# First conditioning sums shared between TensorE and VectorE, squares added and rows normalised on VectorE, tokens loaded first

## The chip, the cores and the metric

One Trainium2 chip, all 8 cores, one launch. Each core runs the same program; a core holds 256 of the 2048 tokens as its own at the end, and works through all of them in the recurrent part. The metric is the device time in microseconds of the slowest core.

## What is computed

One layer of a streaming encoder. A conditioning vector c gives six vectors of 1024 numbers each; the first two shift and scale the normalised tokens ahead of one wide projection. This is the part that matters here:

```python
def rmsnorm(x, w):
    xf = x.astype(jnp.float32)
    y = xf * lax.rsqrt(jnp.mean(xf * xf, axis=-1, keepdims=True) + NORM_EPS)
    return (y * w.astype(jnp.float32)).astype(x.dtype)

def modulate(h, shift, scale):
    return h * (1.0 + scale[:, None, :]) + shift[:, None, :]
...
        mod = jax.nn.silu(c) @ ada_w[l] + ada_b[l]
        shift_a, scale_a, gate_a, shift_m, scale_m, gate_m = jnp.split(mod, N_MOD, axis=-1)
        h = modulate(rmsnorm(x, norm_mix_w[l]), shift_a, scale_a)
        proj = (h @ w_in[l]).astype(f32)
```

Behind it come a retention group and a gated delta group (four heads each, in chunks), an output projection, a second normalisation and modulation, a squared-ReLU network and a last normalisation. Everything is float32; `x` is (1, 2048, 1024).

## The kernel before

Tokens lie transposed: 128 of the 1024 features in the partitions, eight such slices (`KT`), and 512 tokens at a time (`NT`, four such blocks, `b`). A projection is split in high and low parts: `h_high` writes the rounded slice into `hT[:, 0]`, `h_low` the remainder into `hT[:, 1]`, and each weight tile is split the same way, `hi` on ScalarE (L877) and `lo` on GpSimd (L1815). `dense` then issues three matmuls for each of eight slices (L545 to L547). Weight tiles come by SyncE's queue through three buffers `raw`; the split halves are written back to a scratch tensor in memory (`save`, L442), to be read again by later blocks, and a half's slot is free for a new copy by ScalarE only when its save has landed.

The program is a walk of 19 windows (`w`) with 24 steps (`s`) each; window 0 has only weight tiles to do, window 1 begins the first unit of the recurrence with `turn` (L564) of the convolved keys and values. Each engine's list of instructions is written out in this order, so an engine that waits holds up what stands behind it in its list. Token blocks after the first are loaded by SyncE once all of h is written (L488), ahead of later saves.

Before window 0 stands the opening, which makes h for the first block:

- SyncE issues, in this order, the small parameters, `crow` (c broadcast to all partitions), the 512 tokens of all features `xb`, masks, the first weight tile, the gate weights `wg`, and then 16 conditioning pieces `ada_first` of 128 x 1024 (512 KB each). A piece has the weights of 128 outputs in the partitions; even pieces give a scale, odd pieces a shift. They go through six buffers (`ADA_RING`), the first four in `mixA`, two in `mixB`; piece i is issued when piece i - 6 is used (`ada_used`). Then come further weight tiles, masks, constants, two late pieces, rotary tables, and when all 16 are used, the rest of the weights.
- VectorE makes silu(c) (L1682), then `ada_sum` (L1617): multiply a piece by the row and sum along it, one column of the result; behind a scale piece the factor A1 (L1623), behind a shift piece the eight-column shift Bm (L1621).
- ScalarE squares the slices (L939). `first_sums` (L588) has TensorE sum the squares over the features, 32 small matmuls against ones; VectorE takes the mean (L1243), GpSimd the power -1/2 (L1820), VectorE a diagonal (L1248), and `row_everywhere` (L594) spreads the factors to all partitions in PSUM.
- ScalarE copies that row to SBUF (L1101). VectorE normalises three slices from PSUM (L1695), GpSimd five from the copy (L1873).
- ScalarE modulates each slice in two halves (L959) and writes its high part (L966); low parts go to VectorE (odd, L1257) and GpSimd (even, L1824).

The order of VectorE's sums, means and normalisations is this loop, and it sets what waits for what:

```python
            for i in range(2 * KT):
                ada_sum(i)
                if i == 3:
                    mean_squares(0)
                if i == 5:
                    diagonal(0)
                if i == 8:
                    e.wait_ge(S["row_copied"], 1)
                    for j in range(HEAD):
                        e.tensor_tensor(xb[:, j, :], xb[:, j, :], bC, ALU.mult).then_inc(S["xn_head"], 1)
```

Of the kernel before, what the change touches and what calls it, by code (L numbers as in the profile page):

```python
# [21 lines left out]
P = 128  # L22
D = 1024
# [29 lines left out]
HEAD = 3  # L53
# [150 lines left out]
const_in mod_par_in par_in x_in xo_in mask_in rope_in0 rope_in1  # L204
raw0 raw1 raw2 w_hi w_lo w_lo_dve w_used
ada0_slot0 ada1_slot1 ada2_slot2 ada3_slot3 ada4_slot4 ada5_slot5 ada_used crow_in wg_in late0 late1 late_sum
silu_c host_consts wg_split mod_ready late_ready
sq_ready sq_added colsum_ready ms_ready rstd_ready diag_ready row_ready row_copied xn_first xn_head xn_ready hf_ready hf_odd h_hi h_lo_even h_lo_odd
# [9 lines left out]
swapped rk_rot rq_rot rs_out rs_masked ro_out ro_steps own_sq own_var own_pow ro_t tanh_rg y_rg tanh_gz y_gz  # L218
# [6 lines left out]
def build(nc, w_all, w_gate, ada_first, ada_late, c_row, mod_par, par, masks, quad, rmask, xT, xo, rope, rope_own, real, out):  # L225
    ctx = ExitStack()
    with ctx:
# [44 lines left out]
        modp = sb("modp", [P, 80])  # L272
# [50 lines left out]
        nrm, gpar = modp[:, 48:72], modp[:, 72:80]  # L323
# [12 lines left out]
        row0 = th[:, 0, :]  # L336
# [75 lines left out]

        def first_square(j):
            return yk4[:, j, :] if j < 4 else knat3[:, j - 4, :] if j < 7 else vnat3[:, 0, :]
# [6 lines left out]
        def _(e):  # L421
            e.dma_start(modp[:, :], mod_par).then_inc(S["mod_par_in"], 16)
            e.dma_start(realm, real).then_inc(S["mod_par_in"], 16)
            e.dma_start(crow, c_row).then_inc(S["crow_in"], 16)
            e.dma_start(xb[:, :, :], xT[0]).then_inc(S["x_in"], 16)
            e.dma_start(consts[:, 0:2, :], masks[:, 0:2, :]).then_inc(S["const_in"], 16)
# [24 lines left out]
            load(0)  # L451
            e.dma_start(wg[:, :, :], w_gate).then_inc(S["wg_in"], 16)
# [14 lines left out]
            e.wait_ge(S["ada_used"], 2 * KT)  # L467
# [32 lines left out]
        def _(e):  # L500
# [75 lines left out]
            def column_sums(b):  # L576
                e.wait_ge(S["sq_added"], (KT - 1) * b)
# [5 lines left out]
            def first_sums():  # L583
                bC_free("ms_ready", 1)
                for j in range(KT):
                    e.wait_ge(S["sq_ready"], j + 1)
                    for t in range(SUB):
                        m = e.matmul(pm[:, t, 0:2], sub(first_square(j), t), ones[:, 0:2], start=j == 0, stop=j == KT - 1)  # L588
                m.then_inc(S["colsum_ready"], 1)

            def row_everywhere(b):
                e.wait_ge(S["diag_ready"], b + 1)
                bC_free(*(("xn_ready", KT * b) if b else ("row_copied", 1)))
                e.matmul(bC, ones, dg, start=True, stop=True).then_inc(S["row_ready"], 1)  # L594
# [222 lines left out]
            first_sums()  # L817
            row_everywhere(0)

# [48 lines left out]
        def _(e):  # L868
# [67 lines left out]
            def square(b, j):  # L936
                e.wait_ge(S["x_in"], 16 * (b + 1))
                if b == 0:
                    e.activation(first_square(j), xb[:, j, :], ACT.Square).then_inc(S["sq_ready"], 1)  # L939
                    return  # L940
                if j == 0:
                    e.wait_ge(S["gate_out"], b)
                if j >= 3:
                    e.wait_ge(S["sq_added"], (KT - 1) * (b - 1) + j - 2)
                e.activation(sqp[:, j % 2, :] if j else sqrow, xb[:, j, :], ACT.Square).then_inc(S["sq_ready"], 1)

            def modulated(b, j):

                if b:
                    e.wait_ge(S["xn_ready"], KT * (b - 1) + j + 1)  # L950
                else:
                    if j < HEAD:
                        e.wait_ge(S["xn_head"], j + 1)
                    else:
                        e.wait_ge(S["xn_first"], j - HEAD + 1)
                    e.wait_ge(S["mod_ready"], 2 * j + 2)
# [134 lines left out]
            e.wait_ge(S["crow_in"], 16)  # L1091
            e.activation(flat(yc[:, :, :]), crow, ACT.Tanh, scale=0.5).then_inc(S["silu_c"], 1)
            e.wait_ge(S["mod_par_in"], 32)
            e.activation(negA, gpar[:, 0:4], ACT.Exp).then_inc(S["silu_c"], 1)
            for j in range(KT):
                square(0, j)
            for local in range(2):
                hi(local)

            e.wait_ge(S["row_ready"], 1)  # L1100
            e.activation(row0, bC, ACT.Copy).then_inc(S["row_copied"], 1)  # L1101
            e.wait_ge(S["wg_in"], 16)
            e.activation(wgs[:, 0, :, 0:8], wg[:, :, :], ACT.Copy).then_inc(S["wg_split"], 1)
            e.activation(wgs[:, 1, :, 0:8], wg[:, :, :], ACT.Copy).then_inc(S["wg_split"], 1)
            e.activation(wgs[:, 1, :, 8:16], wg[:, :, :], ACT.Copy, scale=0.0).then_inc(S["wg_split"], 1)
            for j in range(KT):
                modulated(0, j)
                h_high(0, j)
            for local in range(2, LEAD):
                hi(local)  # L1110

            for w in range(WALK):
# [4 lines left out]
                for s in range(SLOTS):  # L1117
                    if w == 0 and s == 6:
                        e.wait_ge(S["par_in"], 48)
# [32 lines left out]
                    if w == LAST + 1 and s == 0:  # L1152
                        e.wait_ge(S["sq_added"], (KT - 1) * (NB - 1))
# [903 lines left out]
```

## Time and profile before

| | |
|---|---|
| times of the runs | 1047.18, 1047.8, 1057.5 us; median 1047.8 |
| profiled execution | 1049.0 us |
| its span, slowest core (2) | 1047.2 us |
| spans of the other cores | 1039.4 to 1045.1 us |
| busy, core 2: TensorE matmul | 939.0 us (90%) |
| VectorE, ScalarE, GpSimd | 702.7 (67%), 526.3 (50%), 262.3 us (25%) |
| moved by DMA | 161.38 MB, mean 154 GB/s |

The span goes from the first to the last instruction of one core in one profiled execution; the execution's time is that of the slowest core with what lies around its span, 1.8 us here. Engines are PE (TensorE), PEld (its weight loads, which overlap PE), DVE (VectorE), ACT (ScalarE), POOL (GpSimd) and SP (SyncE). Names with a q are an engine's sequencer, which issues and waits. In a row of the timeline stand the start, the time until the end of the last of its instructions, the engine, the line, the operation, out<-in, shapes, how many, and in brackets the idle time before it and what ended it. One f32 matmul of the program shows as two records.

### The profile page before, as it was taken

Reading aid. Unit: us, or ns where it says so; the run is one execution under the profiler, and the core shown is the slowest. Engines: PE = TensorE matmul, PEld = TensorE weight load, DVE = VectorE, ACT = ScalarE, POOL = GpSimd, SP = SyncE. Lnnn points to the kernel's source line nnn. Section 1 sums busy time; section 2 is a strip of 40 time slices with the busy share of each in tenths; the row PEclk is TensorE's granted clock in tenths of the full one; section 3 lists DMA queues with packets and bytes.
Section 4 is the critical chain, followed back from the end, with each engine's and each line's share of the span. In section 5 each row is a group of like instructions: output and inputs, shape, how many; then the busy total and the mean of one; then the engine's idle time right before and its main releaser. Section 6 shows DMA issues by size and latency. Waiting matters only on the chain. (4 is left out here: it accounts for less than half of the span.)

```text
span 1047.2 us, 17239 instructions; the slowest of 8 cores (1039.4 to 1047.2 us)
## 1 busy us (share of the span) xinstructions
PE 939.0 (90%) x6012; PEld 830.8 (79%) x6012; DVE 702.7 (67%) x1645; ACT 526.3 (50%) x1315; POOL 262.3 (25%) x207
## 2 busy tenths in 40 slices
PE   3285898899999999999999999998898889999997
PEld 3154687688888887888787888887888789999996
DVE  3765868678678677678576566557766576666664
ACT  2243553862644663545664545565353465555452
POOL 0542341220110020100020100113244344444441
PEclk9998898999999999999999999999999989999998
DMA  8699746546534445543334433212222435555551
GB/s 258 201 268 313 247 172 220 175 155 225 160 123 161 156 146 215 158 137 107 120 101 141 124 119 121 81 61 64 82 97 82 142 107 177 180 181 163 181 182 61
DMA packets 60678, 161.38 MB, mean 154 GB/s; under 512 B 5424, under 2 KB 6704, under 8 KB 59952
## 3 DMA queue, kind: packets, MB, share of 16 engines
q1 hardware_dynamic: 55264, 142.97, 42.5%
q10 hardware_dynamic: 5328, 17.30, 5.0%
q8 instruction: 48, 0.79, 0.3%
q14 instruction: 38, 0.31, 0.1%
HBM read 142.43 MB, written 17.83 MB: 153 GB/s over the span
## 5 line engine op out<-in xcount | busy, mean ns | idle before, releaser
L545 PE MATMUL acc<-hT,w 128*128 128x512 f32 (+2 forms) x960 | 359.0, 374 | 25.1 <-POOL hT L1824 13.6
L547 PE MATMUL acc<-hT,w 128*128 128x512 f32 (+2 forms) x960 | 333.5, 347 | 0.0
L546 PE MATMUL acc<-hT,w 128*128 128x512 f32 (+2 forms) x960 | 333.2, 347 | 0.0
L1815 POOL TENSOR_TENSOR w<-raw,w 128x512 fp32r<-128x512 f32 x120 | 161.9, 1352 | 296.2 <-ACT w L877 296.2
L545 PEld LDWEIGHTS acc<-hT,w 128*128 128x128 f32 x960 | 187.0, 195 | 44.8 <-issue 19.5
L547 PEld LDWEIGHTS acc<-hT,w 128*128 128x128 f32 x960 | 186.2, 194 | 23.1
L546 PEld LDWEIGHTS acc<-hT,w 128*128 128x128 f32 x960 | 187.4, 195 | 14.0 <-issue 0.7
L877 ACT ACTIVATE w<-raw 128x512 fp32r<-128x512 f32 x208 | 128.6, 626 | 61.9 <-PE acc L547 32.2
L559 PEld LDWEIGHTS pm<-compact,mixA 128*128 128x128 f32 x512 | 68.4, 198 | 14.5 <-DVE compact L1404 6.9
L1630 DVE TENSOR_TENSOR w<-raw,w 128x512 fp32r<-128x512 f32 x88 | 68.9, 783 | 11.8 <-ACT w L877 11.8
L545 PE MATMUL acc<-hid,w 128*128 128x256 f32 x256 | 73.8, 288 | 2.9 <-DVE xb L1665 2.1
L1328 DVE SCALAR_TENSOR_TENSOR yc<-pg,para,yc 128x512 f32<-128x512 f32 x96 | 73.6, 767 | 0.4
L546 PE MATMUL acc<-hid,w 128*128 128x256 f32 x256 | 72.4, 283 | 0.0
L547 PE MATMUL acc<-hid,w 128*128 128x256 f32 x256 | 72.3, 283 | 0.0
L559 PE MATMUL pm<-compact,mixA 128*128 128x32 f32 x512 | 66.5, 274 | 6.0 <-DVE compact L1404 6.0
L1459 DVE SCALAR_TENSOR_TENSOR states<-states,eg,pm 128x128 f32<-128x128 f32 x52 | 17.9, 345 | 78.0 <-PE pm L702 78.0
L1843 POOL TENSOR_TENSOR small<-small 128x4 f32<-128x4 f32 x16 | 16.1, 1008 | 210.0 <-DVE small L1357 210.0
L1070 ACT ACTIVATE rz<-pm,small 128x128 f32<-128x128 f32 x56 | 20.9, 374 | 76.8 <-PE pm L699 76.4
L553 PE MATMUL pm<-mixA,X 128*128 128x128 f32 x384 | 53.6, 284 | 0.0
L545 PEld LDWEIGHTS acc<-hid,w 128*128 128x128 f32 x256 | 48.9, 191 | 5.3 <-issue 4.8
L553 PEld LDWEIGHTS pm<-mixA,X 128*128 128x128 f32 x384 | 50.5, 197 | 2.2
L1665 DVE SCALAR_TENSOR_TENSOR xb<-acc,small,xb 128x256 f32<-128x256 f32 x64 | 30.7, 481 | 30.0 <-PE acc L547 29.6
(258 smaller groups left out, 1654.6 us busy)
## 6 DMA issues: line engine op xcount, KB each, us to landing
raw<-in_w_all SPq DMA_DIRECT2D x104, 512.0 KB, 3.9
w<-w_split SPq DMA_DIRECT2D x96, 512.0 KB, 4.1
w_split<-w SPq DMA_DIRECT2D x32, 512.0 KB, 6.6
late<-in_ada_late ACTq DMA_DIRECT2D x30, 512.0 KB, 4.7
xb<-in_xT SPq DMA_DIRECT2D x4, 2048.0 KB, 12.1
mixA<-in_ada_first SPq DMA_DIRECT2D x12, 512.0 KB, 7.5
mixB<-in_ada_first SPq DMA_DIRECT2D x4, 512.0 KB, 11.2
late<-in_ada_late SPq DMA_DIRECT2D x2, 512.0 KB, 10.3
```

Source lines behind the costliest of these rows:

```text
L545: e.matmul(bank, whi, x[:, 0, :], start=first, stop=False)
L546: e.matmul(bank, whi, x[:, 1, :], start=False, stop=False)
L547: m = e.matmul(bank, wlo, x[:, 0, :], start=False, stop=last)
L553: m = e.matmul(sub(bank, t), sub(lhs, t), sub(rhs, t), start=True, stop=True)
L559: m = e.matmul(qsub(bank, t), sub(lhs, t), rhs[:, t, :], start=True, stop=True)
L877: e.activation(w2[:, 0, local % HALVES, :], raw[:, tile % NRAW, local % 2 * NT:(local % 2 + 1) * NT], ACT.Copy).then_inc(S["w_hi"], 1)
L1070: e.activation(z_of(n, t), fTR, ACT.Copy, scale=bnk(n)[:, t:t + 1]).then_inc(S["z_ready"], 1)
L1328: ins = e.scalar_tensor_tensor(out=y, in0=pg[:, i, j:j + NT], scalar=cw[:, j:j + 1], in1=y, op0=ALU.mult, op1=ALU.add)
L1459: e.scalar_tensor_tensor(out=s_gdn(n, t + 1) if t + 1 < SUB else s_gdn(n, 0), in0=s_gdn(n, t), scalar=grown(n, 2)[:, t:t + 1], in1=fUpd, o ...
L1630: e.tensor_tensor(w2[:, 1, local % HALVES, :], raw[:, tile % NRAW, local % 2 * NT:(local % 2 + 1) * NT], w2[:, 0, local % HALVES, :].bitca ...
L1665: e.scalar_tensor_tensor(out=x1[:, o, :], in0=acc[:, (GROUP_OF[g] + k // 4) % 2, 0:OWN], scalar=GM[:, o:o + 1], in1=x1[:, o, :], op0=ALU.m ...
L1815: e.tensor_tensor(w2[:, 1, local % HALVES, :], raw[:, tile % NRAW, local % 2 * NT:(local % 2 + 1) * NT], w2[:, 0, local % HALVES, :].bitca ...
```

## The change

Five of the eight shifts, pieces 1, 3, 5, 7 and 9 (`BY_TENSOR`), come in another layout, inputs in the partitions, and are multiplied by TensorE: eight matmuls of 128 x 128 against a column of silu(c), written twice, into one of two PSUM banks (`shift_columns`). A second, small silu(c) by columns (`scol`) is made for this. VectorE keeps the eight scales and three shifts. The squares of the first block are now added on VectorE (`add_square`, as for later blocks), so that TensorE has four column matmuls (`column_sums`). All eight slices are normalised on VectorE from PSUM (`normed`); the copy of the row to SBUF is gone. The tokens come first, in two halves with a semaphore each, crow after them, the first weight tile behind the fourth piece, the gate weights at the end. The split of the gate weights moves into window 0. The order of VectorE's opening is written out by hand.

```diff
+BY_TENSOR = (1, 3, 5, 7, 9)
...
+            e.dma_start(xb[:, 0:4, :], xT[0][:, 0:4, :]).then_inc(S["x_head"], 16)
+            e.dma_start(xb[:, 4:8, :], xT[0][:, 4:8, :]).then_inc(S["x_in"], 16)
+            e.dma_start(consts[:, 0:2, :], masks[:, 0:2, :]).then_inc(S["const_in"], 16)
             e.dma_start(crow, c_row).then_inc(S["crow_in"], 16)
...
             for i in range(2 * KT):
                 if i >= ADA_RING:
-                    e.wait_ge(S["ada_used"], i - ADA_RING + 1)
+                    e.wait_ge(*piece_used(i - ADA_RING))
                 e.dma_start(ada_slot(i), ada_first[i]).then_inc(ADASEM[i % ADA_RING], 16)
+                if i == 3:
+                    load(0)
             for g in range(1, NRAW):
                 load(g)
+            e.dma_start(wg[:, :, :], w_gate).then_inc(S["wg_in"], 16)
...
-            e.wait_ge(S["ada_used"], 2 * KT)
+            e.wait_ge(*piece_used(2 * KT - 1))
+            e.wait_ge(S["ada_cols"], len(BY_TENSOR))
...
+            def shift_columns(j):
+
+                i = 2 * j + 1
+                if j >= 2:
+                    e.wait_ge(S["shift_ready"], j - 1)
+                e.wait_ge(ADASEM[i % ADA_RING], 16 * (i // ADA_RING + 1))
+                for k in range(KT):
+                    m = e.matmul(column_bank(j), sub(ada_slot(i), k), scol[:, 2 * k:2 * k + 2], start=k == 0, stop=k == KT - 1)
+                m.then_inc(S["ada_cols"], 1)
...
             e.wait_ge(S["const_in"], 16)
-            first_sums()
+            column_sums(0)
+            e.wait_ge(S["silu_c"], 5)
+            shift_columns(0)
             row_everywhere(0)
+            for j in range(1, len(BY_TENSOR)):
+                shift_columns(j)
...
-            e.activation(row0, bC, ACT.Copy).then_inc(S["row_copied"], 1)
...
             for j in range(KT):
                 modulated(0, j)
                 h_high(0, j)
+                if j == 0:
+                    for local in range(2):
+                        hi(local)
...
+            mean_squares(0)
+            first_scale(0)
+            diagonal(0)
+            first_scale(1)
+            first_shift(0)
+            normed(0, 0)
...
+            first_shift(6)
+            h_low(0, 5)
+            first_scale(7)
+            first_shift(7)
+            h_low(0, 7)
...
-                e.tensor_tensor(xb[:, j, :], xb[:, j, :], row0, ALU.mult).then_inc(S["xn_first"], 1)
```

VectorE's list between the third shift and the diagonal, before (`pm` is PSUM, `small` small columns, `mixB` a conditioning piece, `dg` the diagonal):

```order
L1617 ISA mixA,small<-mixA,crow,modp 128x1024
L1617 ISA small 128x1
L1621 TENSOR_SCALAR small<-small 128x8
L1243 TENSOR_SCALAR small<-pm 128x4
L1617 ISA mixB,small<-mixB,crow,modp 128x1024
L1617 ISA small 128x1
L1623 SCALAR_TENSOR_TENSOR small<-small,modp 128x1
L1617 ISA mixB,small<-mixB,crow,modp 128x1024
L1617 ISA small 128x1
L1621 TENSOR_SCALAR small<-small 128x8
L1248 TENSOR_TENSOR dg<-consts,small 128x512
```

The same engine now, from the added squares to the first normalised slices (`yk`, `knat`, `vnat` hold the squares, `xb` the tokens):

```order
L1251 TENSOR_TENSOR dg<-dg,vnat 128x512
L1710 SCALAR_TENSOR_TENSOR crow<-yc,crow 128x1024
L1256 TENSOR_SCALAR small<-pm 128x4
L1628 ISA mixA,small<-mixA,crow,modp 128x1024
L1628 ISA small 128x1
L1634 SCALAR_TENSOR_TENSOR small<-small,modp 128x1
L1261 TENSOR_TENSOR dg<-consts,small 128x512
L1628 ISA mixA,small<-mixA,crow,modp 128x1024
L1628 ISA small 128x1
L1634 SCALAR_TENSOR_TENSOR small<-small,modp 128x1
L1641 SCALAR_TENSOR_TENSOR small<-pm,modp,small 128x8
L1266 TENSOR_TENSOR xb<-xb,pm 128x512 x2
```

The mean, which stood behind four pieces, now stands ahead of the first; one piece of its own stands between mean and diagonal, and the shift is read from PSUM.

TensorE's list from its start to the first weight tile, before:

```order
L588 MATMUL pm<-consts,yk 128x2 x16
L588 MATMUL pm<-consts,knat 128x2 x12
L588 MATMUL pm<-consts,vnat 128x2 x4
L594 MATMUL pm<-dg,consts 128x512
L545 MATMUL acc<-hT,w 128x512
```

and now:

```order
L591 MATMUL pm<-consts,dg 128x2 x4
L601 MATMUL pm<-small,mixA 128x2 x8
L607 MATMUL pm<-dg,consts 128x512
L601 MATMUL pm<-small,mixA 128x2 x8
L601 MATMUL pm<-small,mixB 128x2 x8
L601 MATMUL pm<-small,mixA 128x2 x16
L556 MATMUL acc<-hT,w 128x512
```

Of 32 column matmuls four are left; 40 are new, eight of them ahead of the matmul that spreads the row of factors.

SyncE's issues from its start to the end of the conditioning pieces, before:

```order
L424 DMA crow<-in_c_row 128x1024
L425 DMA xb<-in_xT 128x4096
L426 DMA consts<-in_masks 128x256
L436 DMA raw<-in_w_all 128x1024
L452 DMA wg<-in_w_gate 128x64
L456 DMA mixA<-in_ada_first 128x1024 x4
L456 DMA mixB<-in_ada_first 128x1024 x2
```

and now:

```order
L432 DMA xb<-in_xT 128x2048
L433 DMA xb<-in_xT 128x2048
L434 DMA consts<-in_masks 128x256
L435 DMA crow<-in_c_row 128x1024
L463 DMA mixA<-in_ada_first 128x1024 x4
L445 DMA raw<-in_w_all 128x1024
L463 DMA mixB<-in_ada_first 128x1024 x2
```

The ten pieces that follow, and the transfers behind them, keep their order, but for the gate weights, which now come behind the third weight tile.

## Rows read from the trace of the kernel before

**Rows 1.** Timeline, token statistics, 7 to 37 us; last, two weight loads.
```profile
7.86 1.06 ACT L1092 ACTIVATE yc<-crow 128x1024 f32<-128x1024 f32 x1 [5.83 <-DMA crow<-in_c_row]
...
15.06 2.19 ACT L939 ACTIVATE yk<-xb 128x512 f32<-128x512 f32 x4 [6.04 <-DMA xb<-in_xT]
...
27.77 1.85 PE L588 MATMUL pm<-consts,vnat 128*128 128x2 f32 x8
29.66 0.16 DVE L1243 TENSOR_SCALAR small<-pm 128x4 f32<-128x4 f32 x1 [4.24 <-PE pm L588]
...
29.97 1.91 POOL L1820 TENSOR_TENSOR small<-small 128x4 f32<-128x4 f32 x1 [8.77 <-DVE small L1243]
...
34.20 2.07 PE L594 MATMUL pm<-dg,consts 128*128 128x512 f32 x2 [4.58 <-DVE dg L1248]
...
65.78 0.33 PEld L547 LDWEIGHTS acc<-hT,w 128*128 128x128 f32 x1
...
66.45 0.19 PEld L546 LDWEIGHTS acc<-hT,w 128*128 128x128 f32 x1
```

**Rows 2.** Timeline, VectorE's sums and normalisations, GpSimd beside them.
```profile
29.73 1.27 DVE L1617 CUSTOM_DVE_ANT_0 mixB<-mixB,crow,modp 128x1024 f32<-128x1024 f32 x1
...
31.13 1.28 DVE L1617 CUSTOM_DVE_ANT_0 mixB<-mixB,crow,modp 128x1024 f32<-128x1024 f32 x1
...
36.98 8.11 POOL L1873 TENSOR_TENSOR xb<-xb,th 128x512 f32<-128x512 f32 x5 [3.46 <-ACT th L1101]
...
38.25 2.30 DVE L1617 CUSTOM_DVE_ANT_0 mixA<-mixA,crow,modp 128x1024 f32<-128x1024 f32 x1
...
45.03 1.87 DVE L1695 TENSOR_TENSOR xb<-xb,pm 128x512 f32<-128x512 f32 x3
...
59.32 2.38 DVE L1617 CUSTOM_DVE_ANT_0 mixA<-mixA,crow,modp 128x1024 f32<-128x1024 f32 x1
...
61.75 0.24 DVE L1621 TENSOR_SCALAR small<-small 128x8 f32<-128x8 f32 x1
```

**Rows 3.** Timeline, ScalarE's modulation of one slice, VectorE's last low part.
```profile
45.74 1.09 ACT L959 ACTIVATE xb<-xb,small 128x256 f32<-128x256 f32 x2 [8.40 <-DVE xb L1695]
...
46.87 0.63 ACT L966 ACTIVATE hT<-xb 128x512 fp32r<-128x512 f32 x1
...
63.87 0.69 DVE L1257 TENSOR_TENSOR hT<-xb,hT 128x512 fp32r<-128x512 f32 x1 [1.29 <-ACT hT L966]
```

**Rows 4.** Windows: busy (count) of PE, PEld, DVE, ACT, POOL; clock; DMA share; GB/s.
```profile
7.84:32.34 24.50, 13.79 (x64) 13.73 (x64) 10.75 (x20) 6.46 (x12) 3.65 (x3) 1.00 0.92 305
32.34:52.64 20.30, 3.69 (x5) 1.33 (x5) 18.23 (x26) 7.80 (x17) 12.73 (x8) 1.00 0.61 172
52.64:94.18 41.54, 31.73 (x120) 22.87 (x120) 27.40 (x61) 13.77 (x27) 14.49 (x11) 0.99 0.97 277
```

**Rows 5.** Timeline of SyncE's issues: tenth and sixteenth piece, last table, saves.
```profile
25.17 0.33 SPq L456 DMA_DIRECT2D mixA<-in_ada_first  x1
...
48.14 0.33 SPq L456 DMA_DIRECT2D mixA<-in_ada_first  x1
...
54.34 0.65 SPq L466 DMA_DIRECT2D ropeT<-in_rope_own  x1
...
72.69 1.82 SPq L442 DMA_DIRECT2D w_split<-w  x2
```

**Rows 6.** DMA issues at 25.17, 48.14 and 54.34: KB, us to landing.
```profile
mixA<-in_ada_first SPq DMA_DIRECT2D x1, 512.0 KB, 7.2
...
mixA<-in_ada_first SPq DMA_DIRECT2D x1, 512.0 KB, 4.5
...
ropeT<-in_rope_own SPq DMA_DIRECT2D x1, 256.0 KB, 10.7
```

**Rows 7.** Timeline, the long wait near 90 us: ScalarE's copy, then TensorE.
```profile
94.29 0.63 ACT L877 ACTIVATE w<-raw 128x512 fp32r<-128x512 f32 x1 [11.58 <-DMA w_split<-w]
...
99.72 1.12 PE L564 MATMUL pm<-consts,th 128*128 128x128 f32 x4 [11.09 <-DVE th L1335]
```

More of the change, by code:

```diff
@@ L271, in build @@
         hist = sb("hist", [P, HEADS, 2, HIST])
[L272 removed]
+        modp = sb("modp", [P, 80 + 2 * KT])
         crow = sb("crow", [P, D])[:, :]
@@ L335, in build @@
         ms2, rstd2 = small[:, 360:362], small[:, 362:364]
-        row0 = th[:, 0, :]
+        scol = small[:, 364:380]
         conv_w = para[:, 0:48].rearrange("p (h i j) -> p h i j", h=HEADS, i=3)
@@ L411, in ada_slot, with piece_used, column_bank @@
             return flat(mixA[:, 2 * at:2 * at + 2, :] if at < 4 else mixB[:, 2 * at - 8:2 * at - 6, :])
+        def piece_used(i):
+            mine = [k for k in range(i + 1) if (k in BY_TENSOR) == (i in BY_TENSOR)]
+            return S["ada_cols" if i in BY_TENSOR else "ada_used"], len(mine)
+        def column_bank(j):
+            return (bD, bE)[j % 2][:, 0:2]
         def first_square(j):
@@ L581, in column_sums @@
                 m.then_inc(S["colsum_ready"], 1)
[L583 to L589, printed above, removed]
+            def shift_columns(j):
[6 more added lines that the diff above has]
+                m.then_inc(S["ada_cols"], 1)
             def row_everywhere(b):
                 e.wait_ge(S["diag_ready"], b + 1)
-                bC_free(*(("xn_ready", KT * b) if b else ("row_copied", 1)))
+                bC_free("xn_ready", KT * (b + 1))
                 e.matmul(bC, ones, dg, start=True, stop=True).then_inc(S["row_ready"], 1)
@@ L1096, in _ @@
                 square(0, j)
-            for local in range(2):
-                hi(local)
-            e.wait_ge(S["row_ready"], 1)
-            e.activation(row0, bC, ACT.Copy).then_inc(S["row_copied"], 1)
[L1102 to L1105, printed above, removed]
+            e.wait_ge(S["crow_in"], 16)
+            e.activation(flat(yc[:, :, :]), crow, ACT.Tanh, scale=0.5).then_inc(S["crow_tanh"], 1)
             for j in range(KT):
@@ L1609, in delta_mixed, with piece_sum @@
                     mixed(h, gdnw, zgates)
-            def ada_sum(i):
-                j, shift = divmod(i, 2)
-                at = j if shift else KT + j
-                piece = ada_slot(i)
+            def piece_sum(i):
+                piece, at = ada_slot(i), i // 2 + (0 if i % 2 else KT)
                 e.wait_ge(ADASEM[i % ADA_RING], 16 * (i // ADA_RING + 1))
@@ L1681, in _ @@
             e.tensor_scalar(negA, negA, -1.0, None, ALU.mult).then_inc(S["silu_c"], 1)
+            e.scalar_tensor_tensor(out=scol, in0=scol, scalar=one, in1=ccol, op0=ALU.add, op1=ALU.mult).then_inc(S["silu_c"], 1)
+            e.wait_ge(S["silu_c"], 4)
+            e.tensor_scalar(scol, scol, 0.5, None, ALU.mult).then_inc(S["silu_c"], 1)
+            for j in range(1, KT):
+                add_square(0, j)
+            e.wait_ge(S["crow_tanh"], 1)
             e.scalar_tensor_tensor(out=crow, in0=flat(yc[:, :, :]), scalar=one, in1=crow, op0=ALU.add,
                                    op1=ALU.mult).then_inc(S["silu_c"], 1)
[L1684 to L1702 removed]
+            e.wait_ge(S["silu_c"], 6)
+            mean_squares(0)
[4 more added lines that the diff above has]
+            normed(0, 0)
+            normed(0, 1)
+            first_scale(2)
+            first_shift(1)
+            normed(0, 2)
+            first_scale(3)
+            h_low(0, 1)
+            first_shift(2)
+            normed(0, 3)
+            first_scale(4)
+            first_shift(3)
+            normed(0, 4)
+            normed(0, 5)
+            h_low(0, 3)
+            first_scale(5)
+            first_shift(4)
+            first_shift(5)
+            normed(0, 6)
+            normed(0, 7)
+            first_scale(6)
+            first_shift(6)
[3 more added lines that the diff above has]
+            h_low(0, 7)
             for w in range(WALK):
@@ L1713, in _ @@
                 for s in range(SLOTS):
+                    if w == 0 and s == 7:
+                        e.wait_ge(S["wg_split"], 3)
+                        e.tensor_tensor(wgs[:, 0, :, 8:16], wg[:, :, :], wgs[:, 0, :, 0:8].bitcast(F32), ALU.subtract).then_inc(
+                            S["wg_split"], 1)
                     if w == 0 and s == 8:
@@ L2013, in layout @@
         "w_gate": w_in[:, 4096:4104].reshape(KT, P, 8).transpose(1, 0, 2),
-        "ada_first": ada_w[0][:, :2 * D].T.reshape(2, KT, P, D)[::-1].transpose(1, 0, 2, 3).reshape(2 * KT, P, D),
+        "ada_first": np.stack([(first_cols if i in BY_TENSOR else first_rows)[i] for i in range(2 * KT)]),
         "ada_late": ada_w[0][:, 2 * D:].T.reshape(LATE, P, D),
```

122 lines of the change are left out of this document (54 added, 68 removed).

## The prediction

> **What bounds the kernel now.** The page's busy shares come first: TensorE is by far the busiest, so time is to be had only where it is not. Its row of 40 slices shows those places: it is low in the first two and dips again in the fifth. I then read the timeline of the first 66 us, the DMA issues and landings behind it, and the waits near 90 us.
>
> The opening makes h, the normalised and modulated tokens, which the first weight tile multiplies slice by slice. Two things feed it. One is the token statistics: tokens land and ScalarE squares them from 15.06; TensorE sums columns until 29.62, VectorE takes the mean at 29.66, GpSimd the power, and TensorE spreads the row of factors from 34.20 to 36.27 [rows 1]. The other is the sixteen conditioning pieces, each summed by VectorE, the last of them only from 59.32 to 61.7 [rows 2]. ScalarE modulates the last slice behind it, VectorE writes its low part at 63.87 [rows 3], and only then can the first tile end.
>
> Why so late? VectorE waits 4.24 us for the mean [rows 1], and between 37 and 45 it shares the stage with five normalisations on GpSimd: there a piece takes 2.30 us against 1.27 at other times [rows 2]. Pieces have six buffers, so a late sum holds the next load back. The windows show it: 305 GB/s until 32.34, then 172 until 52.64, then 277 with a DMA share of 0.97 [rows 4]. The tenth piece, issued at 25.17, landed 7.2 us later at 32.4; the sixteenth, issued at 48.14, took 4.5 and landed at 52.6 [rows 5, 6]. Between them the queue ran dry.
>
> From there the queue is full, and this decides what an earlier start is worth. TensorE gets through the first weight tiles, then stands still for 11.09 us until 99.72. It waits for VectorE's product, that for ScalarE, and ScalarE stood for 11.58 us at a weight copy until a save had landed at 94.29; that save is the first of the pair issued from 72.69 on [rows 5, 7], over 20 us earlier, behind 2 MB of tokens. So the opening hands over at about 100 us, and that moment is set by how early the DMA stream runs without gaps, not by how early the first matmul starts.
>
> **The change part by part.** All times are those of the profiled execution (span 1047.2 us, time 1049.0).
>
> *The stream.* Between the landing of crow (7.86, when ScalarE starts on it [rows 1]) and that of the tenth piece (32.4) there came 2048 KB of tokens, 128 + 512 + 32 KB, and ten pieces: 7840 KB in 24.5 us, or 1.6 us for 512 KB. The change has tokens first, crow fourth, the first weight tile behind the fourth piece. Counting 1.6 us per 512 KB from the same beginning: first half of the tokens 9.5, second 12.7, masks 13.1, crow 14.7, pieces 1 to 4 at 16.3, 17.9, 19.5, 21.1, weight tile 22.7, pieces 5 to 16 every 1.6 us from 24.3 to 41.9. That is the earliest the sixteenth can land if every buffer is free some 4 us ahead of its turn.
>
> *Statistics.* ScalarE squares the slices at 0.55 us each, until 14.8, and then does the tanh of crow, 1.06 us. VectorE adds squares seven times at 0.6 us (nearest row: 0.69 for another 128x512 sum of two [rows 3]), the last at 15.7. TensorE then has four column matmuls left instead of 32. Each is two records in the trace: eight records took 1.85 us [rows 1], so 17.6. Mean, then power (1.91 us): 19.9; diagonal 0.7: 20.6.
>
> *Columns on TensorE.* A piece is eight such matmuls, 16 records, so 3.5 us by the same row. A weight load lasts 0.33 us until 66 and 0.19 from then on [rows 1]. So the bounds are 2.0, if the columns go at the later pace, and 5.3, if no load overlaps the next (16 x 0.33); I take 3.5, which is a row of the same shape. This is longer than VectorE's 1.40 us per piece (29.73 to 31.13 [rows 2]), but it lies on an idle engine. Piece 2 goes 18.4 to 21.9. The spreading matmul is queued behind it, so the factors come at 24.0 (2.07 us [rows 1]) instead of 22.7: this new wait costs 1.3 us, and VectorE and ScalarE are behind it. Then pieces 4, 6, 8, 10 at 27.5, 31.0, 34.5, 38.0. The tenth's buffer is what the sixteenth piece needs: issued at 38.0, landed 4.5 later [rows 6] at 42.5, 0.6 behind the pure stream. So the sixteenth is 10.1 us earlier than 52.6.
>
> *VectorE.* Eleven sums at 1.40, eight normalisations at 0.62 (three took 1.87 [rows 2]), four low parts, five small shifts. From 24.05: normalise two, 25.3; piece 5, 26.7; shift 2 at 27.8 (waits for 27.5); normalise, piece 7, 29.8; GpSimd now does two weight low parts and one of h, each of which delays one VectorE step by about 1.0 us (2.30 against 1.27): 31.6. Low part, shift, normalise, piece 9, with one more delay, shift: 35.7. Two normalisations, 36.9; low part when ScalarE has slice 4, 38.0; piece 11, shift, piece 12: 41.2; two normalisations, pieces 13 and 14: 45.5; low part, piece 15, one delay, piece 16 with its shift: 50.1. Before, that shift was done at 62.0 [rows 2]: 11.9 us earlier. ScalarE (1.65 us a slice: two halves 1.09, copy 0.63 [rows 3]) and the last low part follow at the same distance as before.
>
> *Behind the pieces.* Before, the last of the transfers that follow was issued at 54.34 and landed 10.7 later, at 65.0 [rows 5, 6], 12.4 behind the sixteenth piece; the next weight load waits for the last piece's sum. These 3210 KB are 10.0 us of pure stream. With the change they end between 42.5 + 10.0 and 42.5 + 12.4, so 10.1 to 12.5 earlier. The next weight load is free at about 50, just ahead of their end, so the queue keeps full. Gate weights move from the opening into the first tile's window: three copies and a subtraction, about 1 us on ScalarE while TensorE still has the first tiles to do. At the end of the opening, save and tokens are queued as before, so the wait near 90 us [rows 7] stays, about as long, and moves as a whole.
>
> **The sum.** The stream gives 10.1 to 12.5, the engines 11.9; the smaller decides. I take 10.8: nearer the low end, as margins at the buffers of pieces 11 to 15 are under 1.5 us. 1049.0 - 10.8 = 1038.2; the median shown, 1047.8, is 1.2 under the profiled time, so **1037.0**. One per cent, 10.5 us, is about what a measurement of this kernel can tell from no change; the forecast lies at this edge.
>
> Row and rule at one point: VectorE's sums stretch from 1.27 to 2.30 us beside GpSimd [rows 2], but the three normalisations that read the spread row from PSUM were timed with GpSimd idle, so no row says whether the eight of now would stretch. The Trainium skill (SBUF — State Buffer, "Who interferes with whom") says that a VectorE instruction with at most one SBUF input and no two-port mode does not contend with GpSimd, while two SBUF inputs do. By it the normalisations and the five shifts stay at 0.62 and 0.24, as summed above; without it up to three of them would take 1.0 more and the last shift would come at 53, still 9 us earlier.
>
> **Rivals.** (a) *VectorE is late.* For: with GpSimd running, each of its steps took 1.0 more, and I counted 4 delays for 9 GpSimd instructions; TensorE's bank turns and ScalarE's low parts hang on it in turn. Each further 1 us after 50 holds the next weight load, and so the stream. Five to seven more: gain 4 to 7, time about 1042. Against: GpSimd is often done before VectorE asks.
> (b) *The stream only moves at the later pace.* At 277 GB/s [rows 4] 512 KB take 1.9 us: from 14.7 the 8.5 MB of pieces and weight tile need 32 us, the sixteenth lands at 47, gain 5.7, time 1042. For: eight cores load at once for longer. Against: 305 GB/s with the same eight cores all loading.
> (c) *No gain.* The long wait [rows 7] swallows it: save and copy would have to land at 94 whatever came before. It would need gaps of 10 us later in the stream; against it stands the share of 0.97 [rows 4]. Time 1046 to 1049.
> (d) *Slower.* VectorE and GpSimd shut each other out at every step: if nearly all of VectorE's 27 steps with two SBUF inputs were stretched by 1.0, the last shift would come at 73 rather than 62, and everything behind it 11 later: 1059. It decides from 16 stretched steps on. In the rows five GpSimd instructions of 8.11 us stretched about six steps, and nine are at hand, so 11 at most; for it speaks only that each such step also delays ScalarE.
> (e) *More.* TensorE's columns at 2.0 us and a stream at 1.5 us per 512 KB: gain 12.5 to 14, time 1034.
>
> **How the numbers follow.** Forecast (gain 9.5 to 12.5) 0.52; (a) and (b) together 0.29; (c) 0.08; (d) 0.05; (e) 0.06. Faster by over 1% is (e) and some four fifths of the forecast: 0.48. Slower by over 1% is (d): 0.05. The rest, 0.47, is within 1%. The range takes in (e), the forecast, and (a), (b): 1034 to 1043.
>
> **What would show it.** Right: the sixteenth piece lands at 42 to 43, the windows have no stretch under 250 GB/s between 10 and 90 us; five groups of 16 column records of about 3.5 us; the last low part near 52; the long wait of TensorE still there, ending near 89; behind 100 us everything a rigid 11 us earlier. Wrong: a gap in the stream between 28 and 45 (buffers freed late), VectorE sums at 2.3 in more than six places, or a longer wait near 80 to 90 with its end still near 95.

## The result and the profile after

The changed kernel takes 1036.6 us, median of 15 runs, against 1047.9 for the kernel before, also 15. The ratio is 0.9892 with a 95% interval of 0.9869 to 0.9916: 11.3 us less, about 1%; the interval reaches from 0.8 to 1.3%. The profiled execution took 1035.53 us, its slowest span 1033.7 (core 2). All ratios here leave out the few executions in which one die ran clearly longer at a lower clock.

The statistics and the start of TensorE's columns, core 2, in the timeline of the kernel after; these answer to [rows 1]:

```profile
8.69 2.19 ACT L956 ACTIVATE yk<-xb 128x512 f32<-128x512 f32 x4 [5.35 <-DMA xb<-in_xT]
...
14.97 0.69 DVE L1251 TENSOR_TENSOR dg<-dg,vnat 128x512 f32<-128x512 f32 x1
...
15.81 1.84 PE L591 MATMUL pm<-consts,dg 128*128 128x2 f32 x8 [15.81 <-DVE dg L1251]
17.76 0.16 DVE L1256 TENSOR_SCALAR small<-pm 128x4 f32<-128x4 f32 x1 [0.96 <-PE pm L591]
...
18.05 3.54 PE L601 MATMUL pm<-small,mixA 128*128 128x2 f32 x16 [0.40 <-DMA mixA<-in_ada_first]
18.07 1.93 POOL L1864 TENSOR_TENSOR small<-small 128x4 f32<-128x4 f32 x1 [17.63 <-DVE small L1256]
...
21.45 2.05 PE L607 MATMUL pm<-dg,consts 128*128 128x512 f32 x2
```

ScalarE starts on the tokens 6.4 us earlier, and the mean stands at 17.76 instead of 29.66, 11.9 earlier. The other 5.5 us come from VectorE's additions: four column products, eight records in 1.84 us, take the place of 32.

TensorE's columns go on from there without a pause, until the first dense matmul; behind them the timeline of SyncE's issue of the sixteenth piece, and that DMA's row (KB, us to landing):

```profile
23.30 3.41 PE L601 MATMUL pm<-small,mixA 128*128 128x2 f32 x16
26.57 3.55 PE L601 MATMUL pm<-small,mixB 128*128 128x2 f32 x16
29.99 6.97 PE L601 MATMUL pm<-small,mixA 128*128 128x2 f32 x32
36.81 0.77 PE L556 MATMUL acc<-hT,w 128*128 128x512 f32 x1
```

```profile
36.98 0.33 SPq L463 DMA_DIRECT2D mixA<-in_ada_first  x1
...
mixA<-in_ada_first SPq DMA_DIRECT2D x1, 512.0 KB, 6.2
```

The issue at 36.98 follows the end of TensorE's fifth piece (29.99 + 6.97 = 36.96). It lands at 43.2, against 52.6 before [rows 5, 6]. The windows, cut like [rows 4] at the landings of the tenth and the sixteenth piece and of the save:

```profile
8.67:31.75 23.08, 15.54 (x67) 14.48 (x67) 17.34 (x30) 9.97 (x18) 6.64 (x4) 1.00 1.02 329
31.75:43.18 11.43, 11.43 (x40) 9.75 (x39) 10.56 (x21) 6.72 (x12) 2.55 (x2) 1.00 0.90 266
43.18:79.64 36.46, 27.93 (x109) 19.97 (x108) 25.75 (x56) 11.11 (x24) 15.44 (x9) 0.86 1.00 314
```

The trough in the middle, 20.3 us at 172 GB/s before, is 11.4 us at 266 now, with TensorE busy in all of it. The stretch behind the sixteenth piece got shorter too, 36.5 us at 314 GB/s in place of 41.5 at 277 [rows 4]. VectorE's side, and one of GpSimd's instructions beside it, answering to [rows 2, 3]:

```profile
27.49 2.20 DVE L1628 CUSTOM_DVE_ANT_0 mixA<-mixA,crow,modp 128x1024 f32<-128x1024 f32 x1
...
33.72 1.28 DVE L1266 TENSOR_TENSOR xb<-xb,pm 128x512 f32<-128x512 f32 x2
...
47.16 1.11 DVE L1646 TENSOR_SCALAR small<-small 128x8 f32<-128x8 f32 x1
50.17 0.69 DVE L1270 TENSOR_TENSOR hT<-xb,hT 128x512 fp32r<-128x512 f32 x1 [1.90 <-ACT hT L980]
...
33.52 1.27 POOL L1868 TENSOR_TENSOR hT<-xb,hT 128x512 fp32r<-128x512 f32 x1 [2.71 <-ACT hT L980]
```

Only one sum is stretched to 2.2 us, one to 1.74, and two small steps to 1.1. The last shift is done at 48.27 (61.99 before), the last low part at 50.86 (64.56). And the long wait of [rows 7]:

```profile
79.75 0.63 ACT L894 ACTIVATE w<-raw 128x512 fp32r<-128x512 f32 x1 [8.92 <-DMA w_split<-w]
...
85.17 1.11 PE L575 MATMUL pm<-consts,th 128*128 128x128 f32 x4 [8.81 <-DVE th L1348]
```

It is still there, for the same save and the same two engines, and on this core ends 14.5 us earlier. Core 2 is the extreme. Over the eight cores its end moves from a mean of 97.0 to 85.1, 11.9 earlier (7.5 to 14.7), its length stays at 8.7 to 8.8 us, and the mean span falls from 1043.3 to 1032.2, by 11.1. About 1 us is given back between 100 and 180 us; from there the distance is rigid almost to the end.

### The profile page after: what moved, and what is told of

The parts are those of the page before. It is cut to its first block and busy times, and to the rows that moved or that the text cites. A ratio compares the mean times of both kernels' runs of the same rounds, so it can differ in the third digit from the quotient of the medians.

```text
span 1033.7 us, 17306 instructions; the slowest of 8 cores (1029.4 to 1033.7 us)
## 1 busy us (share of the span) xinstructions
PE 946.2 (92%) x6036; PEld 838.4 (81%) x6036; DVE 700.7 (68%) x1649; ACT 526.4 (51%) x1315; POOL 256.8 (25%) x202
## 5 line engine op out<-in xcount | busy, mean ns | idle before, releaser
L556 PE MATMUL acc<-hT,w 128*128 128x512 f32 (+2 forms) x960 | 360.0, 375 | 11.3 <-POOL hT L1868 3.1
L1859 POOL TENSOR_TENSOR w<-raw,w 128x512 fp32r<-128x512 f32 x120 | 165.1, 1379 | 273.9 <-ACT w L894 273.9
L894 ACT ACTIVATE w<-raw 128x512 fp32r<-128x512 f32 x208 | 128.5, 626 | 62.8 <-PE acc L558 42.3
L570 PEld LDWEIGHTS pm<-compact,mixA 128*128 128x128 f32 x512 | 68.1, 198 | 15.7 <-DVE compact L1417 6.4
L564 PEld LDWEIGHTS pm<-mixA,X 128*128 128x128 f32 x384 | 50.1, 196 | 2.4
## 6 DMA issues: line engine op xcount, KB each, us to landing
mixB<-in_ada_first SPq DMA_DIRECT2D x4, 512.0 KB, 11.3
```

What stands on the lines that cost most here:

```text
L556: e.matmul(bank, whi, x[:, 0, :], start=first, stop=False)
L564: m = e.matmul(sub(bank, t), sub(lhs, t), sub(rhs, t), start=True, stop=True)
L570: m = e.matmul(qsub(bank, t), sub(lhs, t), rhs[:, t, :], start=True, stop=True)
L894: e.activation(w2[:, 0, local % HALVES, :], raw[:, tile % NRAW, local % 2 * NT:(local % 2 + 1) * NT], ACT.Copy).then_inc(S["w_hi"], 1)
L1859: e.tensor_tensor(w2[:, 1, local % HALVES, :], raw[:, tile % NRAW, local % 2 * NT:(local % 2 + 1) * NT], w2[:, 0, local % HALVES, :].bitca ...
```

## The experiments

Two marks are read from all eight cores of each profiled execution and averaged: when the sixteenth piece has landed, and when TensorE's first matmul behind the long wait starts. The ratio is to the kernel before on the same chip. Two profiled executions of the changed kernel, after and E9, differ by 0.2 us at the first mark and by 0.7 at the second, so a difference of that size says nothing.

| kernel | sixteenth piece | wait ends | apart | ratio | 95% interval |
|---|---|---|---|---|---|
| before | 52.2 | 97.0 | 44.8 | 1 | |
| after | 43.7 | 85.1 | 41.4 | 0.9892 | 0.9869 to 0.9916 |
| E1 three fills on VectorE | 42.8 | 85.0 | 42.2 | 0.9905 | 0.9863 to 0.9947 |
| E2 ten half pieces | 41.1 | 83.0 | 42.0 | 0.9908 | 0.9869 to 0.9947 |
| E3 second tokens later | 42.6 | 81.1 | 38.5 | 0.9887 | 0.9833 to 0.9942 |
| E4 all sums on VectorE | 49.3 | 91.1 | 41.8 | 0.9952 | 0.9921 to 0.9983 |
| E5 order of loads as before | 44.3 | 85.9 | 41.6 | 0.9903 | 0.9882 to 0.9925 |
| E6 column sums on TensorE | 51.2 | 92.5 | 41.3 | 0.9964 | 0.9950 to 0.9978 |
| E7 five normalisations on GpSimd | 42.8 | 84.3 | 41.5 | 0.9890 | 0.9872 to 0.9907 |
| E8 seventh buffer | 41.5 | 83.5 | 42.0 | 0.9880 | 0.9862 to 0.9898 |
| E9 after, again | 43.9 | 84.4 | 40.5 | 0.9871 | 0.9830 to 0.9911 |
| E10 second tokens later, again | 43.7 | 82.3 | 38.6 | 0.9847 | 0.9808 to 0.9886 |
| E11 E8 and E3 together | 42.6 | 81.5 | 38.8 | 0.9830 | 0.9785 to 0.9875 |

E1 to E4 ran on one chip, E5 to E8 on a second, E9 to E11 on a third. My theory S was the prediction's: the DMA stream sets the hand-over near the long wait, so that wait follows the sixteenth piece and not the engines. The rival E was that the chain of engines sets it (VectorE's last shift, ScalarE's last slice, the first tile).

**E1.** Behind the last low part but one, VectorE does three more fills of memory that isn't in use yet:

```
             h_low(0, 5)
+            for spare in (rkown[:, :, :], vown[:, :, :, :], ykown[:, :, :]):
+                e.memset(spare, 0.0)
             first_scale(7)
```

> The changed kernel with three fills of 128x1024 (0.91 us each, 2.7 us) in VectorE's list just ahead of the last scale. Theory S (the DMA stream sets the handover, the engines have slack): the load that waits for the last sum is issued at 47.2 and lands behind a full queue, so 2.7 us later still finds it full; TensorE's long wait ends within 0.7 us of the changed kernel's 85.2, time 1036 to 1037.5. Theory E (the engines' chain up to the last slice sets it): wait and time 2.7 us later, 1039.3.

Core 2, the last fill, the last low part and the end of the long wait:

```profile
47.07 0.91 DVE L1741 MEMSET ykown<- 128x1024 f32 x1 [0.16 <-issue]
...
52.64 0.69 DVE L1270 TENSOR_TENSOR hT<-xb,hT 128x512 fp32r<-128x512 f32 x1 [1.90 <-ACT hT L980]
...
85.90 1.11 PE L575 MATMUL pm<-consts,th 128*128 128x128 f32 x4 [6.78 <-DVE th L1348]
```

The last low part moved by 2.5 us on this core, and over the cores the first tile's first copy out of PSUM moved from 54.0 to 55.8. The end of the long wait stayed at 85.0: the wait became 2.4 us shorter. That is against E, which had it 2.7 later. The sixteenth piece came 0.9 earlier in this execution, so against the pieces the wait ends 0.8 later, no more than two executions of one kernel differ by. The time's own interval, some 4 us to either side, would not have told.

**E2.** Of the last ten pieces only the left half of the columns is loaded; the sums take whatever the right half held.

```
-                e.dma_start(ada_slot(i), ada_first[i])...
+                cut = D if i < ADA_RING else D // 2
+                e.dma_start(ada_slot(i)[:, 0:cut], ada_first[i][:, 0:cut])...
```

> The changed kernel with only the left half of pieces 7 to 16 loaded (the sums then use what an earlier piece left in the right half): 2.6 MB less, 8 us of stream at 1.6 us per 512 KB, and not one instruction less on VectorE or TensorE. Theory S: the long wait ends 4 to 8 us earlier than 85.2 and the time falls to 1029 to 1033. Theory E: the last sum is at most 1 us earlier, time 1035.5 to 1037.

Neither theory: 2.5 MB less, and the sixteenth piece is only 2.6 us earlier, the wait's end 2.1, and the time not clear of the changed kernel's. The windows of core 2 say why (columns as in [rows 4]):

```profile
24.00:32.00 8.00, 8.00 (x39) 8.00 (x39) 7.41 (x13) 5.06 (x10) 4.71 (x3) 1.00 0.62 209
32.00:40.00 8.00, 8.00 (x30) 7.19 (x31) 7.16 (x17) 5.04 (x10) 2.14 (x2) 1.00 0.51 143
```

The DMA stands half idle while TensorE is busy throughout. Pairs of pieces were issued 3.4 us apart, one pair as each of TensorE's pieces was done. So the stream isn't the only limit: buffers come free at the pace of TensorE's columns, and I changed the theory to R: stream and release of buffers form a loop, the slower of them sets the sixteenth piece, and the long wait ends some 42 us behind it as long as the rest is that of the changed kernel.

**E3 and E10.** The 2 MB of the second block's tokens are issued two weight slices later:

```
-                if g % (4 * HEADS) == 4 and b + 1 < NB:
+                if g % (4 * HEADS) == (6 if b == 0 else 4) and b + 1 < NB:
```

> The changed kernel with the second block's tokens (2 MB) issued two weight tiles later in SyncE's list, behind the saves that ScalarE waits for. Theory S: the save that ends the wait lands some 6 us earlier, the wait of 8.8 us shrinks to 2 to 4, and the tokens still come ahead of their squares: time 1030 to 1034. Theory E: the wait is where it was, time 1036 to 1037; or, if the squares then wait for the tokens, as much later as was won.

> The load of the second block's tokens (2 MB) is issued two weight slices later, once more, on this chip. Theory S (what TensorE waits for at 80 to 85 is a transfer that stands behind the 2 MB of tokens): 2 to 4 us less than the changed kernel on the same chip (0.985 to 0.987 of the kernel before), long wait ends at 80.5 to 82. Rival N (the gain of the first run was the chip's): within 1 us of the changed kernel.

The wait now ends 38.5 us behind the sixteenth piece in both, instead of 41.4 in the kernel after and 40.5 in E9, its repeat on E10's chip. Theory S had asked for more: a wait of 2 to 4 us, where 5.3 and 5.7 were measured, and an end at 80.5 to 82, where E10 has 82.3. In E3's ratio no gain is to be seen. On the third chip the median was 1033.8 against 1035.5 of the changed kernel beside it (E9); the two intervals overlap, so a gain in time is not settled, while the mark moved in both runs. ScalarE in E10, core 2, no longer waits for a save there:

```profile
76.87 2.15 ACT L995 ACTIVATE gsums<-consts,gparts 128x128 fp32r<-128x128 f32 x7 [3.83 <-DVE gparts L1329]
...
81.79 1.11 PE L575 MATMUL pm<-consts,th 128*128 128x128 f32 x4 [6.38 <-DVE th L1348]
```

With the save in time, the wait's end is set by the gates' small steps on VectorE. The last of these steps, in the kernel after and in the kernel before:

```profile
76.70 0.17 DVE L1329 TENSOR_TENSOR gparts<-gb,gparts 128x16 fp32r<-128x16 f32 x1
```

```profile
87.78 0.18 DVE L1316 TENSOR_TENSOR gparts<-gb,gparts 128x16 fp32r<-128x16 f32 x1
```

In the kernel after, ScalarE's next input was ready at 76.87, while its copy ahead of that stood until the save had landed at 79.75. So of the 8.9 us in that row's brackets the save by itself cost 2.9, and in the kernel before 6.3 (87.96 to 94.29). That is why moving the tokens could not win the whole wait.

**E4.** TensorE sums no piece; VectorE takes all sixteen, in their order.

```
-BY_TENSOR = (1, 3, 5, 7, 9)
+BY_TENSOR = ()
...
```

> The changed kernel without TensorE's share: all sixteen sums on VectorE, in the order of the pieces, everything else as changed. VectorE gets five sums of 1.40 us more, 7.0 us in all. Theory E: last shift and time 7 us later, 1043.6. Theory S: the sixteenth piece lands later by what its buffer is held longer, 3 to 5 us, time 1039.5 to 1041.5.

The sixteenth piece lands 5.6 later, the wait ends 6.0 later, and by the ratios 0.9952 and 0.9892 the time is 6.3 us more. In time that is nearer to E's figure than to S's, whose size was too small. The two marks move together, as R has it: VectorE holds the buffers longer, and the pieces come later. By itself this run does not tell R from E, as VectorE's last shift comes 7.1 later too, on core 2.

**E5.** The order of loads of the kernel before: crow ahead of the tokens, the first weight tile and the gate weights ahead of the pieces.

> Only the order of the opening's transfers goes back to that of the kernel before: the row of c ahead of the tokens, and the first raw slices and the gate weights ahead of the pieces instead of behind the fourth piece and behind the raw slices. Nothing computed is changed. Theory R (the opening is a loop of the stream and of the release of piece buffers; the bytes put ahead of the pieces move every later piece): sixteenth piece 2.5 to 4 us later than the 43.7 of the changed kernel (46 to 47.5), long wait ends 42 us behind it (87.5 to 90), time 1038.5 to 1041. Rival P (the pieces are held back by the release of their buffers alone, so a later start of the stream is taken up within the ring): sixteenth piece at most 1 us later, time 1036 to 1037.5.

The rival was right: 0.6 us at the sixteenth piece, 0.8 at the wait's end, about as much as two executions of one kernel differ by. The tokens' two halves, a part of the change, stayed. On core 2 TensorE's columns start 1.7 us later and their fifth piece ends 1.7 later, at 38.6; the sixteenth, issued then, takes 5.6 us instead of 6.2. I had counted the bytes put ahead of all pieces, while the last piece waits for TensorE's release.

**E6.** The first block's column sums go back to 32 accumulating products on TensorE.

```
-            column_sums(0)
+            first_sums()
...
-            for j in range(1, KT):
-                add_square(0, j)
```

> The first block's column sums of squares go back to 32 products on TensorE, which accumulate in PSUM as in the kernel before, in place of seven additions on VectorE and four products; the rest of the change stays, TensorE's five pieces behind them. Theory R: from the rows of the kernel after, sixteen products of 128 x 2 took 3.5 us, so 32 take about 7 where 4 products took 1.84 x 8 records before; the statistics are done some 4 to 8 us later, TensorE's pieces start and release their buffers as much later, the sixteenth piece lands at 47 to 52, long wait ends 89 to 94, time 1040 to 1046. Rival E (VectorE saves seven additions of 0.69 us, 4.8 us, which pays for most of what TensorE loses): time 1034 to 1038, sixteenth piece within 2 us of 43.7.

R again, at its far end: 7.4 to 7.5 us at both marks, and 7.5 us in time by the ratios. My 7 us for the 32 products was half of what they are, since a product is two records; in E6, core 2, there are 64 records in 14.1 us, and the columns start at 26.11 instead of 18.05:

```profile
12.44 6.98 PE L599 MATMUL pm<-consts,yk 128*128 128x2 f32 x32 [12.44 <-DMA consts<-in_masks]
19.28 5.26 PE L599 MATMUL pm<-consts,knat 128*128 128x2 f32 x24
24.40 1.85 PE L599 MATMUL pm<-consts,vnat 128*128 128x2 f32 x8
26.11 3.55 PE L609 MATMUL pm<-small,mixA 128*128 128x2 f32 x16
```

**E7.** VectorE normalises three slices, GpSimd the other five from ScalarE's copy of the row.

```
+            e.activation(row0, bC, ACT.Copy).then_inc(S["crow_tanh"], 1)
...
+            for j in range(3, KT):
+                e.tensor_tensor(xb[:, j, :], xb[:, j, :], row0, ALU.mult).then_inc(S["xn_first"], 1)
```

> Five of the eight normalisations of the first block go back to GpSimd, from a copy of the row that ScalarE makes, as in the kernel before; VectorE keeps three. Everything else stays as changed, except that the gate weights count on the same semaphore as the parameters. In the kernel before GpSimd's steps took 8.1 us each and VectorE's sums beside them 1.87 to 2.4 in place of 1.1. Theory R (VectorE stretched by GpSimd's reads of SBUF frees its pieces later): five GpSimd steps of 8 us, some 40 us from 25 on, stretch VectorE's eleven sums by about 1 us each; sixteenth piece 3 to 6 us later (47 to 50); the last shift no longer is last, the last normalised half is, at about 66; time 1039 to 1048. Rival (VectorE is relieved of 5 x 1.28 = 6.4 us of work, which its pieces gain): time 1033 to 1036, sixteenth piece 0 to 2 us earlier.

Time and marks are close to those of the changed kernel (marks 0.9 and 0.7 us earlier, ratio 0.9890). The rival's piece, 0 to 2 us earlier, fits, and its time lies within the interval. Theory R missed, and its figure rested on a misreading of mine: the 8.11 us in [rows 2] are those of all five GpSimd steps, not of each, as the 1.87 are those of three normalisations. In E7, core 2, the five took 8.76:

```profile
23.49 8.76 POOL L1919 TENSOR_TENSOR xb<-xb,th 128x512 f32<-128x512 f32 x5 [3.74 <-ACT th L1119]
...
31.18 2.15 DVE L1636 CUSTOM_DVE_ANT_0 mixA<-mixA,crow,modp 128x1024 f32<-128x1024 f32 x1
```

VectorE's steps are stretched by over 0.3 us at eight places instead of four, and its last shift comes at 49.6, 1.4 later. But the pieces hang on TensorE, and E1 has shown that the end of the opening can be that late for nothing. So who normalises made no difference here that these runs can show.

**E8.** A seventh buffer for the pieces, in memory that a weight slice's high part takes later.

```
-ADA_RING = 6
+ADA_RING = 7
...
```

> A seventh buffer for the pieces (the memory of a weight slice's high part that isn't read before the pieces are through); nothing else is changed, except that the gate weights count on the same semaphore as the parameters. Theory R (in the later part the stream waits for buffers, one pair for each 3.4 us of TensorE): pieces issue one step earlier, sixteenth piece 1 to 2.5 us earlier than 43.7 (41.2 to 42.7), long wait ends 83 to 84.5, time 1033 to 1036. Rival S (the stream of bytes alone sets the pieces): sixteenth piece within 0.5 us, time 1036 to 1037.

R was right: 2.2 us at the sixteenth piece, 1.6 at the wait's end. With the buffer, the last piece is issued at 33.6 on core 2 and lands at 40.8; the window that held the last releases in the kernel after, at a DMA share of 0.89 there:

```profile
32.00:40.00 8.00, 8.00 (x31) 7.23 (x32) 7.16 (x16) 5.04 (x10) 1.76 (x2) 1.00 0.99 325
```

From the first piece's landing at 15.9 that is 15 pieces and a weight slice, 8 MB, in 24.9 us: 337 GB/s. With a share of 0.99, it is now the stream that sets the pieces. The Trainium skill (DMA: Bandwidth & Descriptors, "Bandwidth") puts a core's share at about 358 GB/s when both cores of an HBM domain stream; the 337 here agrees within 6%. The time, 1.2 us less by the ratios, lies within the intervals.

**E9 and E11.** The changed kernel once more, and the seventh buffer together with the later tokens.

> The changed kernel itself, run beside the next two on one chip so that they can be compared with it directly. Expected 0.989 of the kernel before, sixteenth piece at 43.7, long wait ends near 85.

> The seventh piece buffer and the later load of the second block's tokens together, with the gate weights counted on the parameters' semaphore. If the two gains are independent (the ring moves everything 2 us earlier, the load's place then shortens the long wait): sixteenth piece at 41.5, long wait ends at 78.5 to 80, time 1 to 2 us below that of the later load alone. Rival (with the load moved, the wait ends on the steps of the gates on VectorE, which don't come earlier with the pieces): sixteenth piece at 41.5, wait ends at 80.5 to 82, time within 0.7 us of that of the later load alone.

Medians on one chip: 1035.5 (E9), 1033.8 (E10), 1032.4 (E11). E11 has the lowest median, 3.1 us below the changed kernel beside it, but the intervals of the three overlap. The marks decide for neither side: in this execution the sixteenth piece came at 42.6 and the wait ended 0.8 before E10's, where I had expected 41.5 and 2 us or nothing. Whether the ring adds to the later tokens stays open.

## Why the prediction came out

The forecast of 1037.0 met 1036.6. The path held: earlier statistics, buffers released earlier, an earlier sixteenth piece, a long wait that ends earlier, a rigid rest. The sum did not hold in each step, and that its number came out is in part luck, as two misses in it cancel. E4 and E6 move the pieces and the engines' end alike; what tells one from the other is E1 and E7, where VectorE's end comes 1.4 to 2.5 us later on core 2 and the wait's does not, and E2 and E8, where the pieces and the wait come some 2 us earlier and VectorE's last sum, in the mean, only 0.4 and 0.6.

- *The smaller decides*: this step failed. The sum let the gain be the smaller of stream (10.1 to 12.5) and engines (11.9), with the distance from the sixteenth piece to the wait's end unchanged. Over the eight cores the stream's part was too large: the sixteenth piece came 8.4 us earlier and the last transfer behind it 8.2 (9.5 and 10.0 on core 2), so by the rule the gain would have been about 8. The distance, put at no change, shrank from 44.8 to 41.4 and gave another 3.4. Together this is the 11.9 by which the wait's end moved, of which 11.1 are left in the mean span. On core 2 it is 9.5 and 5.1.
- *What closed the 3.4*: this stays open. E1, E2 and E4 to E9 each change something and have 40.5 to 42.3, so none of them takes it back. On core 2 the weight slice and the tokens ahead of the save, which stand behind VectorE's last sum and the last parts of h, were issued 14 us earlier, and the gap at 64 to 72 us in the stream before (DMA share 0.84) closed; that is, by the share, about 1.3 of the 5.1 us.
- *Statistics*: predicted last square 15.7, column sums 17.6, power 19.9; measured 15.66, 17.65 and 20.0. E6 shows that the additions carry the change: without them TensorE's columns start 8.1 us later, and 7.5 of the 11.3 us are gone.
- *Columns on TensorE*: 3.5 us per piece from a row of the same shape, measured 3.41 to 3.55, and neither end of 2.0 to 5.3. The chain ended at 36.96, not 38.0.
- *The stream*: predicted landings of pieces 1 to 4 and the weight slice 16.3 to 22.7, measured 16.0 to 22.5. For the sixteenth, 42.5 against 43.2 rests on two misses that partly cancel: it was issued 1.0 earlier than I said and took 6.2 us instead of 4.5. The 4.5 came from a row [rows 6] in which the queue had run dry; here two pieces stood ahead of it. Rival (b) had the stream at 277 GB/s all along; it ran at 329 to the tenth piece and at 266 from there to the sixteenth. The reading that pure stream and buffers lie close together held: E2 takes bytes away and the release of buffers becomes the limit, E8 adds a buffer and the stream does, and each wins only 2 to 3 us.
- *Order of the loads*: in my sum the new order and the other parts carried the earlier pieces alike. E5 takes back the order and loses about 1 us (0.9903 against 0.9892), which is not clear of the intervals; the two halves of the tokens were not taken back by any run. E4 and E6 lose 6.3 and 7.5 us, together more than the gain, so these two parts are not independent: to take back either one already makes the buffers late.
- *VectorE*: four delays counted, four found; last shift at 48.3 instead of 50.1. Some 2 us more on this chain did no harm that shows (E1), so rival (a) was not near. Rival (d) needed 16 stretched steps; E7, with five GpSimd steps more, had eight.
- *Normalisations from PSUM*: 1.28 us for two (33.72 to 35.00) beside a GpSimd step from 33.52 to 34.79, and 1.28 for the two at 23.54 with GpSimd idle. The Trainium skill (SBUF — State Buffer, "Who interferes with whom") says that a VectorE instruction with at most one SBUF input, outside the two-port modes, does not contend with GpSimd; that row bears it out.
- *Behind the pieces*: the last of the transfers that follow landed at 55.0 on core 2, 10.0 earlier, just under the predicted 10.1 to 12.5.
- *The long wait*: that it "stays, about as long, and moves as a whole" held in the mean (8.7 and 8.8 us, 11.9 earlier), but not on the core shown, where it was 11.1 and is 8.8 us and ended at 85.2 instead of near 89. That core's span fell by 13.5 us, the mean by 11.1.
- *No window under 250 GB/s*: of the windows of 8 us one missed, 64 to 72, with 234; its DMA share was 0.97, so the stream didn't stop.

Also left open: why about 1 us is given back between 100 and 180 us. The granted clock is low at other places there in the two kernels (0.54 at 110 to 120 us after, 0.71 at 120 to 130 before, core 2), but no run isolates it.

## What to carry to other kernels

When a ring of buffers is released by several engines, find which engine's release the last load waits for, and compare that moment with what the bytes alone would take; a gain on either side stops where the other begins, and what two parts lose when taken back one by one (6.3 and 7.5 us here) need not add up to what they won (11.3). Of a wait further on, ask what it ends on and what else was ready by then: this one ended on a save, and only 2.9 of the 8.9 us were due to it alone. And read how many instructions a grouped row stands for before its time is used as that of one.

## What the runs showed of the hardware

In these two kernels the granted clock of the opening can't be read from its row alone. In the kernel before it shows 1.00 all along 48 to 64 us, yet its dense matmuls come 0.43 us apart there and last 0.63, as they do where the kernel after shows 0.50. In the kernel after the row shows 1.00 until 46, then 0.50, the 1.2 GHz level, until 56; the windows and the matmuls of core 2:

```profile
44.00:46.00 2.00, 0.96 (x3) 0.48 (x3) 1.97 (x5) 1.72 (x3) 0.12 (x1) 1.00 0.89 308
...
48.00:50.00 2.00, 1.65 (x3) 0.83 (x3) 0.27 (x1) 1.58 (x3) 0.24 (x1) 0.50 1.01 313
```

```profile
38.24 0.63 PE L556 MATMUL acc<-hT,w 128*128 128x512 f32 x1
...
42.80 0.39 PE L558 MATMUL acc<-hT,w 128*128 128x512 f32 x1
...
49.31 0.63 PE L558 MATMUL acc<-hT,w 128*128 128x512 f32 x1
...
56.48 0.39 PE L557 MATMUL acc<-hT,w 128*128 128x512 f32 x1
```

At 38 the row says 1.00 and a matmul takes 0.63, from 42.8 on 0.39, then 0.63 again once TensorE had stood still for 2.75 us, and 0.39 from 56. The duration of a matmul was the surer sign of the two levels here; before its first change the row showed 1.00 at either.
